# Decoder layer on eight cores: x loads ordered after the fourth modulation slab, w_o scaling ordered after the first query rotation

**Profile.** The page is one execution under the profiler, slowest core; times in us unless marked ns, Lnnn a source line. Parts: engine busy times, 40 slices in busy tenths (PEclk is TensorE's granted clock), DMA queues, the critical chain, the costliest instruction groups (busy, mean ns, idle before and its releaser), DMA issues.

```text
span 2591.9 us, 50630 instructions; the slowest of 8 cores (2584.0 to 2591.9 us)
## 1 busy us (share of the span) xinstructions
PE 2360.6 (91%) x14231; PEld 1170.5 (45%) x14486; DVE 1882.5 (73%) x3840; ACT 1524.8 (59%) x3287; POOL 1124.1 (43%) x1538
## 2 busy tenths in 40 slices
PE   1888878999999999999999995699999999999998
PEld 1333434544544454454545453344444444444443
DVE  3567747777777777777777765588787878788786
ACT  1666646766666666666666664365554646455552
POOL 3122043443444454344434442246555555545554
PEclk9899989999999999999999996799999999999999
DMA  9997122423411121110000016231111110201111
GB/s 177 169 183 140 41 90 39 79 53 65 78 50 29 47 50 50 26 42 34 26 26 34 34 56 191 76 104 74 50 58 59 49 66 34 82 26 74 41 43 49
DMA packets 75826, 174.38 MB, mean 67 GB/s; under 512 B 7497, under 2 KB 44873, under 8 KB 74866
## 3 DMA queue, kind: packets, MB, share of 16 engines
q1 hardware_dynamic: 48562, 128.10, 14.6%
q0 software_dynamic: 26992, 43.03, 11.8%
HBM read 180.03 MB, written 51.40 MB: 89 GB/s over the span
## 4 chain that ended last, share of the span: by engine, by line
PE 63%; DVE 12%; ACT 10%; issue 9%; DMA 3%; POOL 2%; DVEq 1%; ACTq 0%; SPq 0%; another core or an unknown queue 0%; POOLq 0%
PE bank L1007 22%; PE bank L813 15%; PE bank L1019 11%; ACT P L1040 2%; DVE mrow L1569 2%; DVE bank L1564 2%; DMA w_ga<-w_ada 2%; DVE ya L1645 2%; ACT sq L1040 2%; ACT L1040 2%; PE bank L736 1%; PE bank L834 1%; PE bank L916 1%; PE bank L754 1%; ACT hp L1040 1%
## 5 line engine op out<-in xcount | busy, mean ns | idle before, releaser
L1007 PE MATMUL bank<-h2T,w_up 128*128 128x512 bf16 x2759 | 608.4, 380 | 12.1 <-DVE halo L1733 5.3
L1007 PEld LDWEIGHTS bank<-h2T,w_up 128*128 128x128 bf16 x2816 | 275.4, 98 | 343.1 <-issue 13.4
L1019 PE MATMUL bank<-w_down_sb,fbuf 128*128 128x512 bf16 x1376 | 305.0, 379 | 1.8
L1040 ACT ACTIVATE acc<-bank,cb,cw 128x512 f32<-128x512 f32 x352 | 273.0, 778 | 30.6 <-POOL fbuf L2003 29.1
L1761 DVE SCALAR_TENSOR_TENSOR acc<-bank,cw,acc 128x510 f32<-128x510 f32 x352 | 263.3, 748 | 37.0 <-DVE acc L1758 0.5
L1758 DVE SCALAR_TENSOR_TENSOR acc<-bank,cw,acc 128x511 f32<-128x511 f32 x352 | 261.3, 742 | 38.6 <-ACT acc L1040 32.0
L2003 POOL TENSOR_TENSOR fbuf<-acc,acc 128x512 bf16<-128x512 f32 x176 | 224.1, 1273 | 29.3 <-ACT acc L1040 24.9
L1863 POOL TENSOR_TENSOR rn<-mv,small 128x1 f32<-128x1 f32 x162 | 37.8, 233 | 457.8 <-DVE mv L1435 456.2
L1019 PEld LDWEIGHTS bank<-w_down_sb,fbuf 128*128 128x128 bf16 x1408 | 136.9, 98 | 161.5 <-issue 0.6
L1564 DVE COPY_PREDICATED bank<-cst,bank 128x256 f32<-128x256 int32 x264 | 110.8, 420 | 113.4 <-PE bank L916 113.3
L1040 ACT ACTIVATE halo<-bank 128x2 f32<-128x2 f32 x352 | 60.1, 171 | 212.7 <-PE bank L1007 211.6
(11 more groups left out here) (254 smaller groups left out, 4772.4 us busy)
## 6 DMA issues: line engine op xcount, KB each, us to landing
xr<-x_main SPq DMA_DIRECT2D x33, 512.0 KB, 4.5
s_x<-xr SPq DMA_DIRECT2D x33, 512.0 KB, 3.4
xa<-s_x SPq DMA_DIRECT2D x33, 512.0 KB, 3.3
xb<-s_x SPq DMA_DIRECT2D x32, 512.0 KB, 3.2
xr<-x_pre SPq DMA_DIRECT2D x31, 512.0 KB, 8.4
out<-xb SPq DMA_DIRECT2D x30, 512.0 KB, 2.6
s_up<-w_up POOLq DMA_DIRECT2D x8, 1408.0 KB, 15.3
w_up<-s_up SPq DMA_DIRECT2D x11, 1024.0 KB, 8.9
```

The costliest lines, as they stand in the source:

```text
L1007: m = te.matmul(bk[:, :], lhsT=w_up[c // 4][:, kc, (c % 4) * 128:(c % 4 + 1) * 128], rhs=h2T[:, kc, :], start=(kc == 0), stop=(kc == KC - 1))
L1019: m = te.matmul(bk[:, :], lhsT=fbuf[:, kk, s * 128:(s + 1) * 128], rhs=w_down[:, kk, half * 512:(half + 1) * 512], start=(kk == 0), stop=( ...
L1040: ac.activation(out=out, in_=in_, func=func, **kw).then_inc(s.sem, s.up(*event))
```

**Timings so far.**

- three runs: 2595.62, 2596.64, 2848.81 us (median 2596.64)
- profiled execution, its own time: 2593.49 us
- its span, slowest core (core 0): 2591.9 us (cores from 2584.0)
- PE busy: 2360.6 us, 91% of the span
- DVE busy: 1882.5 us, 73%
- ACT busy: 1524.8 us, 59%
- POOL busy: 1124.1 us, 43%
- mean granted TensorE clock, core 0: 0.973
- DMA engines' busy share, 64 to 300 us: 0.79
- DMA engines' busy share, 300 to 330 us: 0.07

**Task.**

```python
mod = c_act @ w_ada + b_ada
shift1, scale1, gate1, shift2, scale2, gate2 = split(mod, 6)
h  = layer_norm(x) * (1 + scale1) + shift1
qa, ka, va, ra, lra, qb, kb, vb, gates = split(h @ w_in)
log_a = log_sigmoid(lra @ w_lr + b_lr) / 16
y_a = rms_norm(gla_chunked(qa, ka, va, log_a)) * silu(ra)      # gated linear attention
y_b = swa_with_sinks(rope(qb), rope(kb), vb, sinks)            # window of 128
y  = sigmoid(g_a) * y_a + sigmoid(g_b) * y_b
x  = layer_norm_affine(alpha * x + gate1 * (y @ w_o))
h2 = layer_norm(x) * (1 + scale2) + shift2
u  = causal_conv3(h2 @ w_up);  f = gelu(u_gate) * u_val
x  = layer_norm_affine(alpha * x + gate2 * (f @ w_down))
```

**Change tried.** Three edits. SP waits, before it issues the x loads of group 1, until the fourth slab (`slab(3)`) has landed. POOL no longer issues `slab(4)` to `slab(10)` right behind w_k; it issues them after the rstd units of group 0, once the last x tile of group 1 has landed. And POOL's order in step 0 of the mix becomes kv, ln of tile 1, qb, wo 0 to 3, D, wo 4 to 7. What is computed stays the same.

```diff
--- before.py
+++ after.py
@@ -110,7 +110,7 @@
 DVE_PRE = [("ln0", "b", 0), ("ln", "n", 0), ("ln", "n", 1), ("ln", "n", 2), ("ln", "n", 3), ("z", "g", 0), ("z", "g", 1), ("w", "g", 0), ("G", "b", 0),
            ("z", "g", 2), ("G", "b", 1), ("w", "g", 1), ("G", "b", 2), ("z", "g", 3), ("G", "b", 3), ("w", "g", 2), ("G", "b", 4), ("w", "g", 3), ("G", "b", 5),
            ("xT", "n", 1), ("xT", "n", 3), ("G", "b", 6), ("G", "b", 7)]
-POOL_FIRST = [("ln", 0, 0), ("ln", 0, 1), ("ln", 0, 2), ("ln", 0, 3)]
+POOL_FIRST = [("ln", 0, 0), ("ln", 0, 1), ("ln", 0, 2), ("ln", 0, 3), ("slabs", 0, 0)]
 POOL_PRE = [("ln0", "b", 0), ("ln", "n", 0), ("ln", "n", 1), ("ln", "n", 2), ("ln", "n", 3), ("casts", "g", 0)]
 
 
@@ -144,8 +144,7 @@
             ("D", 0, 0): [("S", 0, 3)]}
 DVE_JOIN = {("xT", 0, 0): [("Gb", 0, 0), ("Gb", 0, 1)], ("kv", 0, 0): [("Gb", 0, 2)], ("z", 0, 0): [("GT", 0, 1), ("Gb", 0, 3)],
             ("qb", 0, 0): [("GT", 0, 3)]}
-POOL_JOIN = {("kv", 0, 0): [("wo", 0, 0), ("wo", 0, 1)], ("qb", 0, 1): [("wo", 0, 2)], ("ln", 1, 0): [("wo", 0, 3)],
-             ("D", 0, 0): [("wo", 0, kc) for kc in range(4, 8)]}
+POOL_JOIN = {("qb", 0, 1): [("wo", 0, kc) for kc in range(4)], ("D", 0, 0): [("wo", 0, kc) for kc in range(4, 8)]}
 
 
 def joined(order, places):
@@ -539,6 +538,7 @@
             const(d_flag, flag[:, :], flag_d[:, :])
             const(d_gn, gnorm_bc[:, :], gnorm_d.partition_broadcast(128))
             const(d_sink, sink_bc[:, :], sinks_d.partition_broadcast(128))
+            sy.wait_ge(d_w[slab_key[3]].sem, d_w[slab_key[3]].of("ada", 3))
             for i in GROUPS[1]:
                 load_x(i - NPRE)
             for g in range(NG):
@@ -1842,8 +1842,6 @@
                 slab(i)
             cast(w_sm, 0, 272, d_wsm)
             weights(("k", 0))
-            for i in range(4, 11):
-                slab(i)
             po.memset(small[:, 0:1], LN_EPS)
             po.memset(small[:, 1:2], RMS_EPS)
             po.memset(small[:, 2:3], 1.0)
@@ -1913,6 +1911,10 @@
             for name, g, a in POOL_RUN:
                 if name == "ln":
                     pre_ln(g, a)
+                elif name == "slabs":
+                    after(d_x[xslot(GROUPS[1][-1] - NPRE)], GROUPS[1][-1] - NPRE)
+                    for i in range(4, 11):
+                        slab(i)
                 elif name == "casts":
                     casts_in(g, a)
                 elif name == "kvlast":
```

**Outcome.** The kernel needs nearly the same time, 0.29% less.

The changed kernel takes 2588.64 us in the median (9 runs), the kernel before 2595.62 us on the same chip. The ratio is 0.9971, with a 95% interval of 0.9958 to 0.9984: 7.5 us less (0.0029 x 2595.6), between 4.2 and 10.9 us. 7.5 us is within 2%, in the range of 2578 to 2591 us, and well short of the 12.2 us of the sum. The profiled execution ran 2588.85 us with a span of 2587.3 us on its slowest core, core 1 (core 0 before). In the mean over the 8 cores the span falls from 2587.6 to 2581.9 us, by 5.7 us.

What follows compares the result with a forecast made beforehand. It took PE, busy 91% of the span, as the bound, with gains only where it stands or runs slowly: 0 + 9.4 + 1.5 + 1.3 = 12.2 us, giving 2584.4 us, range 2578 to 2591 us.

Steps and rivals of the forecast that it cites:

- the 12.2 us of the sum: Whole kernel: total forecast gain, 0 + 9.4 + 1.5 + 1.3 us.
- What follows on POOL has cover: POOL after the q rotation: T and the w_o chunks end before their readers need them; cover left 5 us.
- it moves as a whole: Rest of the kernel: bound by PE and starting from these points, it shifts earlier by the full gain.
- Rival 3: First two steps: negm and two score operations each wait for a 2.35 us product, losing 5 to 6 us; chance 0.13.
- The 9.4 us at the query transposes: Before the query transposes: PE's 9.38 us wait for POOL's rotation of the queries goes.
- The 1.5 us for PE's fallen clock: ga matmuls and transposes after that wait: without the lowered clock they take 1.14 + 0.40 us less.
- negm before U: PE's stand before the U matmuls: negm's 2.06 us shrinks, half a T operation of stall left, gain 1.3 us.
- The rule's case: At negm: a POOL product begun just before 350.2 us takes the 1.3 us back, leaving a gain of 10.9 us.
- Part one: Start: x loads after the fourth slab, seven slabs after them; slabs earlier by 10.3 us, w_k unchanged, gain 0 us.
- Rival 1: Start: x loads get less than an equal share, w_k comes first; total gain 20 us, 2577 us; chance 0.12.
- Rival 2: U matmuls: the shorter stand leaves PE's clock at 2.4 GHz, 4 us more gained, 2580 us; chance 0.15.
- Rival 4: Start: group-1 x loads land late and replace w_k as the wait, slower, 2598 us; chance 0.05.

Runs made afterwards that it cites:

- e3: Changed kernel with step 0's flag multiplication of U done in PSUM before the add, instead of SBUF to SBUF; ratio 0.9954 to the kernel before.
- e7: Changed kernel with each product of w_o chunks 4 to 7 cut into four instructions of 256 columns; one execution, 2585.35 us, no ratio.
- e4: Changed kernel with SP holding the group-1 x loads until w_k has landed, not the fourth slab; ratio 0.9964 to the kernel before.

**Why the prediction came out as it did.**

- **The step that failed is "What follows on POOL has cover", with "it moves as a whole".** It compared the ends of the w_o products with who reads them, and held the U updates to be work that only moves. In the mean PE's U0 moved by 10.6 us and the first update by 9.9 us (368.2 to 358.3), while products 4 to 7, which wait for their loads, moved by 2.2 to 3.2 us (the last began at 363.0 before and at 359.8 after). The second step's updates therefore fell beside them: on core 0 before, they ran at 369.7 us, after the last product; on core 1 of after they begin at 359.4 us, with two products and the gnorm product still to come. 3.6 us of the gain were given back in U0 to U1, 2.3 to 2.6 of them by this collision (e3, e7). No wait for w_o or T appeared, so the cover of the readers itself was right.
- **Rival 3** had the right kind of wait, VectorE beside products 4 to 7 in the first two steps, and named 5 to 6 us and three operations, negm and two score operations. It was one to three of the four flag multiplications on each core (before, one of the 32 on all cores, at 1.73 us), and the second step's negm on four of the eight; and 3.6 us in all. The other two kinds of score operation, the masked copy and the row maximum, took 0.43 us at most.
- **The 9.4 us at the query transposes** came from the slowest core. The wait is 6.88 to 10.01 us on the eight cores, 7.9 in the mean, and that is what the mean moved (8.1 less 0.4 from the start gives 7.7). The term was 1.5 us too large.
- **The clock.** The 1.5 us for PE's fallen clock came and was more: ga and transposes take 3.62 and 0.61 us. From qT to first scores the mean stretch falls from 11.0 to 8.9 us, 2.1 us, so this term was 0.6 us too small.
- **negm before U.** Forecast 1.3 us; U0 moved 0.4 us more than the scores (10.6 and 10.2), and the stand before U fell from 4.0 to 3.5 us in the mean. The term was mis-sized by 0.9 us, and it came from the slowest core again: negm took 2.06 us there and 1.12 us in the mean, and 0.67 us in the mean after. The rule's case, that a product takes the gain back, came on two of the eight cores (2.28 and 1.77 us). At U0 the parts give 10.6 us where the sum had 12.2.
- **Part one.** The fourth slab let PE go on at 43.8 us in the mean, 6.9 us earlier, where 10.3 us were taken off; the x loads cost the slabs two thirds of what I read out of the stretch. w_k: 1.4 us earlier where 0 was forecast, which is about the difference between two kernels of one start (63.1 and 64.2). That w_k would give way to the x loads is shown by e4: with the loads behind it, it comes at 55.9 us, 5.8 us earlier, and it is the x loads that take this. Rival 1 did not occur, nor would it have brought its 20 us: e4 makes its first scan 5.3 us earlier than before and ends the pre-pass no earlier, since the row's round trip takes it. That wait lay in the trace of before, at 165.50 us; the prediction followed the start no further than its first group.
- **Rival 2**: the clock is at 0.70 in 350 to 360 us, the U matmuls still take 1.01 us, so the lower level stayed, on all eight cores. **Rival 4**: no scan waits for x loads; the first statistics on core 1 start at 53.5 us.
- **The numbers**: 2588.64 us lies in the range, 4.2 us above the forecast of 2584.4 us, which started from the median of three runs, 2596.64 us, where nine give 2595.62 us. The gain fell 4.7 us short (12.2 - 7.5). In the traces 1.6 us were short at U0 (12.2 - 10.6) and 3.6 us went after it, 5.2 us together.

On the rule cited in the prediction: the trace agrees that one VectorE operation waits for the whole of a POOL operation (2.49 us beside a product of 2.35 us), and adds two things. The operation held here is a multiplication of one SBUF tensor by a column, and by the recorded starts it can be up to 0.06 us ahead of the product that holds it (e7, 358.90 and 358.96 us).

The Trainium skill (SBUF — State Buffer, "Who interferes with whom") says that tensor_scalar can enter a mode that uses both ports and then contends for the shared pair; the Trainium skill (VectorE: DVE Perf Modes, "Mode 2×_2P — use both read ports for one tensor") rules that mode out for an operand in PSUM. The runs agree: 0.35 us from SBUF when free and up to 2.49 us beside POOL, 0.49 us from PSUM whether POOL works or not. Read ahead of time, that section of the Trainium skill would have put lines 1604 and 1984 (1982 in the kernel before) side by side.

**What to carry to other kernels.**

Taking away a wait shifts one engine's work against another's, and the question is not only who reads the result, but what now lies beside what: list the long POOL operations that stay where they are, and the VectorE operations from SBUF that slide under them. Such a collision is made smaller by reading from PSUM or by cutting the POOL operation; each gave 2.3 to 2.6 us of one stretch here, and each left what it did not reach, negm in e3 and the gnorm product in e7. And an earlier start is worth nothing until the next serial step is followed through: two buffers of 2 KB, stored and reloaded amid large transfers, ate the 5.8 us that w_k gained; with a third buffer 4.0 us of 6.2 us reached the end of the pre-pass.

**What was not expected of the hardware.**

- A multiplication of 128x256 fp32 by a column takes 0.35 us in SBUF, is held for up to 2.49 us by a POOL product that began 0.01 us before it (360.82 and 360.83 us), and with POOL's operation cut in four, to 0.72 us each, takes at most 0.93 us in 29 of 32 cases. The other three took 2.34 us beside a product that was recorded 0.05 to 0.06 us after them. In PSUM it takes 0.49 us and is not held.
- A store of 2 KB beside large transfers takes 4.3 us until the next issue on the queue that waits for it, the load after it 4.7 us (e4, core 0). On core 0 of the kernel before the store's part is 1.2 us (123.56 to 124.75 us) to 7.4 us (127.01 to 134.44 us).
- The x loads of group 1 cost the four slabs 6.9 us in the mean, and w_k 5.8 us (e4 against after): what they no longer take from the one, they take from the other.
